# Delta-net layers: multiplications of constants by the identity while TensorE waits for the inverses of a duo

**Trace summary.** One profiled execution on the slowest core, in us unless ns is written; L12 is line 12 of the kernel. 1 busy time (PEld: TensorE's weight loads), 2 busy tenths in 40 slices (PEclk: granted clock), 3 DMA queues, 4 the chain that ended last, 5 costly groups with the idle time before them and its releaser, 6 DMA issues. The chain is left out here.

```text
span 1854.9 us, 20297 instructions
## 1 busy us (share of the span) xinstructions
PE 1663.2 (90%) x7907; PEld 923.9 (50%) x7907; DVE 575.6 (31%) x1670; ACT 415.1 (22%) x1063; POOL 70.9 (4%) x61
## 2 busy tenths in 40 slices
PE   6897698999989898999989899998899869899996
PEld 5787674333337544333337433332688766433332
DVE  0576633111121523111123311111258563311113
ACT  1574132101012422110110201100367412211111
POOL 1001100000000000000000000000001100000000
PEclk9998899999999999999999999999999889999998
DMA  8703159999996237999998699998660235899995
GB/s 215 205 18 85 32 205 342 371 393 397 392 383 234 109 114 298 393 398 393 392 355 309 219 365 393 398 393 299 171 172 27 74 103 203 322 393 397 394 392 198
DMA packets 276571, 507.62 MB, mean 274 GB/s; under 512 B 29785, under 2 KB 98761, under 8 KB 276474
## 3 DMA queue, kind: packets, MB, share of 16 engines
q1 hardware_dynamic: 271258, 487.41, 72.7%
q0 software_dynamic: 5216, 18.88, 2.6%
HBM read 495.73 MB, written 10.52 MB: 273 GB/s over the span
## 5 line engine op out<-in xcount | busy, mean ns | idle before, releaser
L614 PE MATMUL bank<-WGU,SC 128*64 128x512 f32 x1536 | 339.2, 594 | 2.7 <-ACT SC L666 2.7
L614 PEld LDWEIGHTS bank<-WGU,SC 128*64 128x64 f32 x1536 | 107.6, 137 | 211.0 <-issue 207.5
L648 PE MATMUL bank<-WD,SC 128*64 128x512 f32 x640 | 148.7, 597 | 17.3 <-ACT SC L675 12.4
L722 DVE COPY XT<-bank 64x512 f32<-64x512 f32 x128 | 88.1, 688 | 227.8 <-PE bank L648 226.9
L671 ACT ACTIVATE SC<-bank 128x256 f32<-128x256 f32 x64 | 24.5, 383 | 472.7 <-PE bank L614 472.7
L614 PE MATMUL bank<-M,SC 128*64 128x512 f32 x512 | 120.7, 624 | 8.8 <-DMA M<-moe_w_up 8.8
L659 PE MATMUL bank<-XT,SC 128*128 128x512 f32 x256 | 117.9, 603 | 5.9 <-DVE XT L722 5.9
L716 DVE TENSOR_TENSOR SC<-SC,bank 128x256 f32<-128x256 f32 x64 | 26.6, 416 | 279.2 <-ACT SC L671 279.2
L1538 PE MATMUL bank<-XT,WGU 128*128 128x256 f32 x384 | 91.8, 398 | 11.7 <-ACT WGU L1930 11.7
L1538 PE MATMUL bank<-XT,M 128*128 128x256 f32 x384 | 89.5, 393 | 13.7 <-PEq L154 10.1
L648 PE MATMUL bank<-M,SC 128*64 128x512 f32 x384 | 89.7, 598 | 9.3 <-ACT SC L675 9.3
(11 more groups left out here) (251 smaller groups left out, 2042.0 us busy)
## 6 DMA issues: line engine op xcount, KB each, us to landing
WGU<-moe_w_gate SPq DMA_DIRECT2D x96, 1024.0 KB, 14.5
WGU<-moe_w_up SPq DMA_DIRECT2D x96, 1024.0 KB, 14.3
WD<-moe_w_down SPq DMA_DIRECT2D x40, 2048.0 KB, 16.8
M<-moe_w_down SPq DMA_DIRECT2D x24, 2048.0 KB, 18.7
M<-moe_w_gate SPq DMA_DIRECT2D x32, 1024.0 KB, 15.9
M<-moe_w_up SPq DMA_DIRECT2D x32, 1024.0 KB, 15.4
M<-a_w_in SPq DMA_DIRECT2D x24, 512.0 KB, 6.1
WGU<-a_w_in SPq DMA_DIRECT2D x24, 512.0 KB, 6.6
```

What stands on the lines that cost most here:

```text
L614: last = k.nc.tensor.matmul(k.bank[6][64 * c:64 * c + 64, :], self.T["XG"][:, kk, 64 * b:64 * b + 64], weights[:, kk, :, 256 * c:256 * c + ...
L648: last = k.nc.tensor.matmul(k.bank[7][64 * c:64 * c + 64, :], self.T["HT"][:, f % 2, f // 2, :], weights[:, f, 512 * c:512 * c + 512], sta ...
L722: last = self.k.nc.vector.tensor_copy(self.T["Y"][64 * b:64 * b + 64, 512 * c:512 * c + 512], self.k.bank[7][64 * c:64 * c + 64, :])
```

**Timings so far.**

- time, median of 3 runs: 1861.0 us (1857.45 to 1863.79)
- the profiled execution: 1857.06 us, span 1854.9 us
- mean granted clock of TensorE in the span: 0.964
- PE busy: 1663.2 us (90%)
- DVE busy: 575.6 us (31%)
- ACT busy: 415.1 us (22%)
- PE idle ahead of the products with the inverses (L1798), both layers: 38.5 us, ended by DMA WD<-inverses

**Reference program.**

```python
def _chunk_gated_delta(q, k, v, g, beta):
    ...
    m = jnp.where(strict, kk * gamma, 0.0) * beta[..., :, None]
    tri = m + jnp.eye(c, dtype=F32)
    rhs = jnp.concatenate([v * beta[..., None], k * (beta * jnp.exp(G))[..., None]], axis=-1)
    sol = lax.linalg.triangular_solve(tri, rhs, left_side=True, lower=True, unit_diagonal=True)
    ...
    def step(state, inp):
        u_c, w_c, aqk_c, qd_c, kd_c, d_c = inp
        v_new = u_c - jnp.einsum("bhck,bhkv->bhcv", w_c, state)
        o_c = jnp.einsum("bhck,bhkv->bhcv", qd_c, state) + jnp.einsum("bhts,bhsv->bhtv", aqk_c, v_new)
        state = state * d_c[..., None, None] + jnp.einsum("bhck,bhcv->bhkv", kd_c, v_new)
        return state, o_c
```

**Patch.** At the start of phase C, ahead of its wait for the inverses, TensorE now multiplies the identity with 512 columns of constants, into bank 6 of PSUM: 4 times for the first duo and 15 times for the second. Nothing reads these products. The wait that keeps bank 6 from being overwritten while it is read moves from the state's matmuls to the start of the phase: for the first duo it waits until ScalarE has read the z of the first three pairs (L1980), for the second until VectorE has added the outputs of the first duo (L2247).

```diff
             def phase_c(d):
+
+                if d == 0:
+                    wait(pe, "z_ready", PAIRS - 1)
+                else:
+                    wait(pe, "of_ready", 2 * d)
+                keep_clock(k, (4, 15)[d], 6)
                 wait(pe, "inverse_in", 64 * d + 64)
                 wait(pe, "y_zero", d + 1)
...
                 for r in range(2):
                     wait(pe, "vk_ready", 2 * d + r + 1)
-                    if r == 0:
-                        if d == 0:
-                            wait(pe, "z_ready", PAIRS - 1)
-                        else:
-                            wait(pe, "of_ready", 2 * d)
                     for i, pp, x in FOUR:
```

**Forecast.** The prediction took TensorE's waits for the inverses, and the slow restarts after them, as the bound: 1.5 us and 1.9 us make 3.4 us a layer, 6.8 us in two, so 1861.0 - 6.8 = 1854.2 us, range 1849.5 to 1860.5.

**After the run.** The edit hardly moved the run time (-0.41%).

| | before | after |
|---|---|---|
| median | 1857.9 us (7 runs, 1856.58 to 1863.79) | 1850.22 us (7 runs, 1849.43 to 1855.58) |
| ratio | | 0.9959, 95% interval 0.9944 to 0.9974 |
| the profiled execution | 1857.06 us, span 1854.9 us | 1855.58 us, span 1853.5 us |

The kernel became faster by 0.41%, between 0.26% and 0.56%. The profiled execution of after is the longest of its seven, so its span is no measure of the gain; its stages are.

The account below looks back on a forecast made before the run.

Parts of the forecast that it names:

- What bounds the stretch: Where the change acts, TensorE waits for the inverses, 4.28 us ahead of the first duo and 15.03 us ahead of the second.
- Four multiplications start at the full clock after a rest of 1.6 us and outlast the first wait by 0.9 us: First duo's wait: four take 3.6 us from 174.24 us, ending about 177.85 us, 0.9 us after the inverses landed.
- the feared start at half the clock: First duo, strongest way to end slower: four take 7.2 us, end 4.5 us late; 1861.4 to about 1865 us; slower 0.07.
- The first duo nets 1.5 us: First duo: products give back 1.83 us and reductions 0.57 us, less the delay: 1.5 us.
- The second duo's inverses move up: Second duo: VectorE waits for the first duo's products too, so these inverses should come earlier; no separate size given.
- The fifteen leave 1.5 us idle, so the clock holds in the second duo, 1.9 us: Second duo's wait: fifteen take 13.5 of 15.03 us without delay; products give back 1.83 us, reductions little.
- The experts pass the gain on: Experts behind the delta-net layers, TensorE busy nearly throughout: if they pass on 3.4 us a layer, 6.8 us in two.

**Why the prediction was right, and where it was not.**

The main cause of the gain is TensorE's clock at the moment the inverses land. In each delta-net layer TensorE waits twice, once for each duo of head pairs, for inverted blocks that come by DMA. Before, it had been idle for 4 to 15 us and began the products with them at 1.2 GHz (granted clock 0.50): 3.78 us for a group that takes 1.95 us at 2.4 GHz. With multiplications of 512 columns in the waits the kernel took 0.9965 (0.9952 to 0.9978) of the time before; with as many multiplications of 16 columns, which leave TensorE resting, 0.9990 (0.9982 to 0.9999), and the slow restarts were back. That is 4.2 of 7.0 us by the medians, and 0.25 of 0.35 points by the ratios; for what is left the clock is not shown to be the cause. The waits moved without any multiplication gave 1.0003 (0.9985 to 1.0021).

The prediction was 6.8 us less time, 1854.2 us. Two timings of the change gave ratios of 0.9959 (0.9944 to 0.9974) and 0.9965: 7.6 and 6.5 us of some 1858 us. The median of 1850.22 us lies 4.0 us below the forecast, 3.1 us of it because the kernel before has a median of 1857.9 us over seven runs where the forecast started from 1861.0 us over three. The mechanism holds, except for one step in the second duo. That the sum came so near is in part luck. In the traces of before and after, the second duo's parts shrank by 2.2 us together where 3.8 us were forecast, the first duo's by 3.6 us where 3.0 us were, and the kernel gained 0.3 to 1.8 us more than the two stages lost.

- **What bounds the stretch.** TensorE waits for inverses, and the multiplications cost only where they outlast the wait. Right: TensorE was busy 28 us more and the kernel was faster.
- **Four multiplications start at the full clock after a rest of 1.6 us and outlast the first wait by 0.9 us.** Right: they began after 1.62 us in both layers and took 3.70 us, so the feared start at half the clock, with 7.2 us for the four, did not come. In layer 0 the products began at 177.86 us in place of 176.96 us, directly behind the last multiplication.
- **The first duo nets 1.5 us.** Right in kind and a little small beside the trace of before: from the last product of the preparation to the keys' matmuls with the state its part fell from 21.8 and 21.7 us to 19.9 us, so 1.8 us in each layer. The reductions behind the products were priced at 2 x 1.16 = 2.32 us at the full clock, and 16 records of them in one group take 1.95 us. But the trace of before was a costly sample. In the three other kernels that leave the first wait without 512 columns of work the part is between 20.0 and 22.0 us, so beside their six first duos the gain is 0.1 to 2.1 us, 0.9 us on average.
- **The second duo's inverses move up.** Right: they landed 58.5 and 58.9 us behind the last product of the preparation, in place of 60.3 and 60.2 us.
- **The fifteen leave 1.5 us idle, so the clock holds in the second duo, 1.9 us.** This step failed, in two ways. The thirty records took 13.04 us, not 13.5, in a wait of 15.3 and 15.6 us, not 15.03, and the rest was 2.2 to 2.6 us. And after such a rest the clock can hold or fall: in both traces of the change it held in layer 3, where the products took 2.05 us, and fell in layer 0, where they took 2.81 and 3.40 us; with the fifteen alone, and nothing in the first wait, it fell in both layers. The stretch from the products to the keys' matmuls fell from 13.2 us to 12.7 us in layer 0 and to 11.05 us in layer 3: 0.5 and 2.2 us, 2.7 us together where 3.8 us were forecast. The whole part, from the last group of work ahead of the wait, fell by only 0.5 and 1.8 us. With seventeen multiplications, and rests of 1.0 and 0.5 us, the stretch was 11.04 us in both layers; with eight, and a rest of 8.2 us, the products took 3.78 and 3.40 us.
- **The experts pass the gain on.** Borne out as far as it can be read: the two delta-net stages lost 5.8 us in one trace of the change and 6.2 us in another, and the kernel 7.6 and 6.5 us. Beside the traces with the waits alone or with 16 columns the stages lost less, 4.4 to 4.9 us.
- **What the sum left out.** With multiplications of 16 columns, and the restarts as slow as before, the kernel still took about 0.1% less time (0.01% to 0.18%), 1.9 us by the ratio and 2.7 us by the medians. In the traces the additional instructions change the waits of 2 to 6 us behind a branch at the end of the experts: shorter by 3.4 us at the end of layer 2, longer by 4.3 us at the end of layer 0. Whether this accounts for the 0.1% is open, since the profiled executions show no net gain from it.

The Trainium skill, in TensorE: Matmul & The Clock Gate, section "What's actually happening", says that the gate watches activity in a window that runs freely, so that the point of a transition depends on where in it the work falls. The traces agree with that: equal rests of 2.21 and 2.22 us in one execution led to products of 3.40 us and of 2.05 us. No run here shows the window itself.

The waits alone, the four alone, the fifteen alone and the four with eight were timed on a chip where executions of the kernel before spread from 1850.1 to 1865.5 us. Their intervals, some 0.18% to either side, could hardly tell the halves of a 0.4% gain from nothing, and the sizes above come from their traces and from the later timing of the whole change beside its variants. The whole change was not timed on that chip. The four with eight gave 1.0003 (0.9987 to 1.0019), which rules out the 0.2% that 3.6 us for the first duo would be and leaves room for the 0.1% that 0.9 us a layer would be; how much each duo gives in the time of the kernel stays open.

**What to carry to other kernels.**

Where an engine waits on a short chain of DMA and then starts serial work, compare the first group after the wait with the same group later: here 3.78 us against 1.95 us said at once about what a warm restart is worth. Filler work pays by when it ends: let it run until just before, or slightly past, the data's arrival, since overshooting by 0.9 us in the first duo cost less than the restart, while stopping 2.2 to 2.8 us short lost the clock in four restarts of six. To credit such a gain to the work and not to the shift of code, time the same instructions with next to no work in them.

**What the runs showed of the hardware that was not expected.**

- In layer 0 of the kernel after, the clock fell after the rest, not in it: the granted clock was 1.00 through 2.22 us of rest and a mean of 0.70 over the 2.82 us of work that followed. With eight multiplications in place of fifteen it fell in the rest: a mean of 0.83 over 8.20 us, and 0.50 over the products.
- The wait behind the branch over the experts' overflow was 2.0 us at the end of layer 0 and 5.2 us at the end of layer 2 before, and 6.3 and 1.85 us after; nineteen multiplications of 16 columns moved it in the same way (6.15 and 1.85 us). In all six traces with multiplications for the second duo it was 5.9 to 6.4 us at the end of layer 0, and in the three without them 2.0 us there. The Trainium skill, in Runtime: NRT & Kernel Launch, section "Instruction fetch mechanics", says that a taken branch breaks the sequential prefetch of instructions and can force a fetch before execution goes on; waits that change with the instructions added hundreds of us ahead of the branch would fit that, but no run here shows the fetch.
